# Transposes and router logits per token tile, and the next layer's first steps inside the combine block

**Profiler page.** The page is one execution under the profiler, slowest core; times in us unless marked ns, Lnnn a source line. Parts: engine busy times, 40 slices in busy tenths (PEclk is TensorE's granted clock), DMA queues, the critical chain, the costliest instruction groups (busy, mean ns, idle before and its releaser), DMA issues. The chain is left out here.

```text
span 1187.9 us, 12359 instructions
## 1 busy us (share of the span) xinstructions
PE 1011.3 (85%) x4288; PEld 692.1 (58%) x4289; DVE 641.2 (54%) x941; ACT 518.8 (44%) x886; POOL 249.4 (21%) x188
## 2 busy tenths in 40 slices
PE   2999999997896599999089999999979849999960
PEld 2787676554463466666077866764536527776630
DVE  5784244454323677776449723455361255777736
ACT  6545333536113365564254443345441125556622
POOL 1553213205000211110344331231230010111011
PEclk9999999999898799999588999999989968999985
DMA  5426001200205899993461721211030088999825
GB/s 189 167 96 259 36 19 71 106 1 27 98 1 226 333 348 414 418 418 154 171 221 72 249 80 44 71 36 71 1 124 0 36 322 331 407 410 412 360 83 206
DMA packets 45666, 210.47 MB, mean 177 GB/s; under 512 B 4256, under 2 KB 8608, under 8 KB 29216
## 3 DMA queue, kind: packets, MB, share of 16 engines
q1 hardware_dynamic: 38688, 184.45, 40.2%
q0 software_dynamic: 6912, 25.17, 5.8%
HBM read 171.85 MB, written 37.75 MB: 176 GB/s over the span
## 5 line engine op out<-in xcount | busy, mean ns | idle before, releaser
L1071 POOL TENSOR_TENSOR w_lo<-ring,w_hi 128x512 fp32r<-128x512 f32 x104 | 139.1, 1347 | 264.4 <-ACT w_hi L661 262.9
L1474 DVE TENSOR_TENSOR gu_lo<-w_gu,gu_hi 128x2048 fp32r<-128x2048 f32 x64 | 146.5, 2291 | 87.7 <-ACT gu_hi L1346 87.7
L415 PE MATMUL bank<-hT_hi,w_hi 128*128 128x512 f32 x416 | 175.8, 423 | 9.2 <-ACT conv L661 5.5
L415 PE MATMUL bank<-hT_lo,w_hi 128*128 128x512 f32 x416 | 164.1, 395 | 0.0
L415 PE MATMUL bank<-hT_hi,w_lo 128*128 128x512 f32 x416 | 164.0, 394 | 0.0
L1346 ACT ACTIVATE gu_hi<-w_gu 128x2048 fp32r<-128x2048 f32 x64 | 122.3, 1913 | 75.2 <-PE bank L1243 75.2
L1243 PE MATMUL bank<-w_down,hidT 128*128 128x512 f32 x256 | 115.4, 593 | 1.5 <-ACT hidT L1371 1.5
L1243 PE MATMUL bank<-gu_hi,xT_hi 128*128 128x512 f32 x256 | 105.3, 411 | 6.4 <-DVE xT_lo L1479 6.4
L1234 POOL DMA_INDIRECT xe<-h,idx x32 | 41.9, 1308 | 296.0 <-DVE ye L1541 213.6
L1243 PE MATMUL bank<-gu_hi,xT_lo 128*128 128x512 f32 x256 | 101.9, 398 | 0.0
L1243 PE MATMUL bank<-gu_lo,xT_hi 128*128 128x512 f32 x256 | 101.8, 397 | 0.0
(11 more groups left out here) (242 smaller groups left out, 1665.3 us busy)
## 6 DMA issues: line engine op xcount, KB each, us to landing
w_gu<-in_w_moe SPq DMA_DIRECT2D x64, 1024.0 KB, 11.0
w_down<-in_w_moe SPq DMA_DIRECT2D x32, 1024.0 KB, 7.2
ring<-in_w_in SPq DMA_DIRECT2D x24, 1024.0 KB, 4.8
y<-ye SPq DMA_DIRECT2D x32, 512.0 KB, 5.9
y<-zeros SPq DMA_DIRECT2D x2, 5120.0 KB, 19.9
residual<-arena SPq DMA_DIRECT2D x2, 2048.0 KB, 13.5
ring<-in_w_out SPq DMA_DIRECT2D x4, 1024.0 KB, 4.8
arena<-residual SPq DMA_DIRECT2D x2, 2048.0 KB, 8.0
```

The costliest lines, as they stand in the source:

```text
L415: return pe.matmul(out, lhsT, rhs, start=start, stop=stop, skip_group_check=True)
L1071: pool.tensor_tensor(w_lo[:, n % 2, HALF[part], :], ring[:, slot % 2, HALF[part], at:at + P], w_hi[:, n % 2, HALF[part], :].bitcast(F32), ...
L1474: tt(w_lo[:, part, :], w_gu[:, e % GU_AHEAD, part, :], w_hi[:, part, :].bitcast(F32), ALU.subtract).then_inc(vector.done, vector.step(f"w_ ...
```

**Timings so far.**

| what | us |
|---|---|
| the profiled execution, and its span in the profile | 1190.14, 1187.9 |
| TensorE busy in the span | 1011.3 (85%) |
| VectorE, angle computation in the setup | 6.22 to 11.92 |
| first instruction of the mixers, layer 1 and layer 2 | 19.49 and 594.77 |
| first matmul of the first projection, layer 1 and layer 2 | 27.01 and 605.39 |
| last addition of the output projection in layer 1 | 362.77 to 364.05 |
| first instruction of the experts' block, layer 1 | 367.85 |
| logits plus bias, layer 1 | 381.68 |
| transposes of the first gathered tokens, layer 1 | 395.82 to 397.79 |
| first and last gather issued in the combine, layer 1 | 573.34 and 584.21 |
| DMA from 367.8 to 392.0 | 350 GB/s, busy share 0.89 |

**Reference program.**

```python
for l in range(DEPTH):                       # 2 layers, 512 tokens, width 1024
    h = rms_norm(x, norm_mix_g[l])
    proj = h @ w_in[l]
    ...                                      # four mixers: block attention, SSD, mLSTM, MLA
    x = x + jnp.concatenate([y_a, y_b, y_c, y_d], axis=-1) @ w_out[l]
    h2 = rms_norm(x, norm_ffn_g[l])
    x = x + hier_moe(h2, ...)                # h2 @ w_group (4), h2 @ w_router (16), softmax,
                                             # best group, best two of its experts, 16 experts
return rms_norm(x, final_norm_g)
```

**Change tried.** Three parts. In the mixers' output projection, TensorE transposes each token tile of the normalised h2 and multiplies it with the router weights between the projections of later tiles; ScalarE and VectorE copy the transposed tile between their other work; the logits come out with tokens on partitions. The experts' block loses its transposes, copies and logits. In the setup and in the combine, TensorE transposes h for the layer to come, and SyncE loads its parameters and its first two weight slots. In the setup x is loaded first, and VectorE normalises before it computes the angles. To make room, one expert weight slot is placed in the ring. After the last layer the combine does the same with padding.

```diff
+def load_ahead(sp, A, layer, par, ring, arrived):
+
+    sp.dma_start(par[:, :], A["params"][bass.ds(layer, 1), :, :].rearrange("o p n -> (o p) n")).then_inc(arrived, 16)
+    for n in range(2):
+        width = P if SLOTS[n] in UNITS else 2 * P
+        sp.dma_start(ring[:, n, :, 0:width], A["w_first"][bass.ds(layer, 1), n, :, :, 0:width].rearrange("o p k n -> (o p) k n")).then_inc(arrived, 16)
+
+
+def turn_rows(pe, tensor, vector, bank, h_tm, ident, i):
+
+    pe.wait_ge(vector.done, vector.at(f"h{i}"))
+    for k in range(KD):
+        m = pe.transpose(bank[k][:, i * P:(i + 1) * P], h_tm[:, i, k * P:(k + 1) * P], ident)
+    m.then_inc(tensor.done, tensor.step(f"turn{i}"))
...
             @block.sync
             def _(sp):
+                for i in range(NT):
+                    sp.dma_start(x_tm[:, i, :], A["x"][i * P:(i + 1) * P, :]).then_inc(x_in[i], 16)
+                    if i == 1:
+                        sp.dma_start(const[:, :, :], A["const"]).then_inc(constants_in, 16)
                 sp.dma_start(ccols[:, :], A["ccols"]).then_inc(loaded, 16)
                 sp.dma_start(pos[:, :], A["positions"].partition_broadcast(P).rearrange("p o t -> p (o t)")
                              if len(A["positions"].shape) == 2 else A["positions"]).then_inc(loaded, 16)
+                load_ahead(sp, A, 0, par, ring, ahead_in)
+                sp.wait_ge(ahead_in, 48)
+
+            @block.tensor
+            def _(pe):
+                pe.wait_ge(constants_in, 16)
                 for i in range(NT):
-                    sp.dma_start(x_tm[:, i, :], A["x"][i * P:(i + 1) * P, :]).then_inc(x_in[i], 16)
-                sp.dma_start(const[:, :, :], A["const"]).then_inc(constants_in, 16)
+                    turn_rows(pe, tensor, vector, bank, h_tm, C["ident"], i)
...
             @block.vector
             def _(dve):
+                for i in range(NT):
+                    normalise(dve, scalar, vector, x_tm[:, i, :], h_tm[:, i, :], ms, i)
                 dve.wait_ge(loaded, 32)
...
                 then(dve.scalar_tensor_tensor(turn[:, :], ang[:, :], -1.0, ang[:, :], ALU.mult, ALU.max))
                 then(dve.tensor_scalar(turn[:, :], turn[:, :], -1.0, float(np.pi / 2), ALU.mult, ALU.add), "angles")
-                for i in range(NT):
-                    normalise(dve, scalar, vector, x_tm[:, i, :], h_tm[:, i, :], ms, i)
                 dve.wait_ge(constants_in, 16)
...
-                sp.dma_start(par[:, :], A["params"][bass.ds(layer, 1), :, :].rearrange("o p n -> (o p) n")).then_inc(par_in, 16)
-                for n in range(NSL + 2):
+                for n in range(2, NSL + 2):
                     if n == 2:
                         sp.dma_start(A["residual"].rearrange("(i p) d -> p i d", p=P), x_tm).then_inc(x_kept, 16)
                     if n == 4:
+                        sp.dma_start(w_rt[:, :, :], A["w_router"][bass.ds(layer, 1), :, :, :].rearrange("o p k n -> (o p) k n")).then_inc(router_in, 16)
...
                 def norm(_):
                     for k in range(KD):
-                        for i in range(NT):
-                            m = pe.transpose(bank[k][:, i * P:(i + 1) * P], h_tm[:, i, k * P:(k + 1) * P], C["ident"])
-                        m.then_inc(tensor.done, tensor.step(f"hT{k}"))
                         free[k] = vector, f"hT{k}"
...
+                def turned(i):
+
+                    claim(2 * i, vector, f"flat{i}")
+                    claim(2 * i + 1, vector, f"flat{i}")
+                    pe.wait_ge(vector.done, vector.at(f"h{i}"))
+                    for k in range(KD):
+                        m = pe.transpose(bank[2 * i + k // 4][:, (k % 4) * P:(k % 4 + 1) * P], h_tm[:, i, k * P:(k + 1) * P], C["ident"])
+                    m.then_inc(tensor.done, tensor.step(f"turn{i}"))
+
+                def logits(i):
+
+                    if i == 0:
+                        pe.wait_ge(router_in, 16)
+                    pe.wait_ge(scalar.done, scalar.at(f"flat{i}"))
+                    pe.wait_ge(vector.done, vector.at(f"flat{i}"))
+                    for k in range(KD):
+                        m = mm(bank[0][:, i * NR:(i + 1) * NR], h2T[:, k, i * P:(i + 1) * P], w_rt[:, k, :], k == 0, k == KD - 1)
+                    m.then_inc(tensor.done, tensor.step(f"logits{i}"))
...
+                        if i >= 2:
+                            logits(i - 2)
+                        if i >= 1:
+                            turned(i - 1)
+                    logits(NT - 2)
+                    turned(NT - 1)
+                    logits(NT - 1)
...
                 def norm(_):
-                    act.wait_ge(par_in, 16)
+                    hi(0, 0)
                     for k in range(KD):
-                        if k == KD // 2:
-                            hi(0, 0)
+                        if k == 2:
                             hi(0, 1)
-                        act.wait_ge(tensor.done, tensor.at(f"hT{k}"))
                         act_to(hT_hi[:, k, :], bank[k][:, :], ACT.Identity, f"hT{k}", scale=pcol("g_mix", k))
...
+                def flat(i):
+                    act.wait_ge(tensor.done, tensor.at(f"turn{i}"))
+                    act_to(h2T[:, 0:KD // 2, i * P:(i + 1) * P], bank[2 * i][:, :].rearrange("p (k t) -> p k t", k=KD // 2), name=f"flat{i}")
+
                 def out(_):
                     for i in range(NT):
+                        if i:
+                            flat(i - 1)
                         act.wait_ge(vector.done, vector.at(f"x{i}"))
 
                         root_mean_square(act, scalar, x_tm[:, i, :], h_tm[:, i, :], ms, eps, i)
+                    flat(NT - 1)
...
+                def flat(i):
+                    dve.wait_ge(tensor.done, tensor.at(f"turn{i}"))
+                    dve.wait_ge(scalar.done, scalar.at(f"flat{i}"))
+                    dve.tensor_copy(h2T[:, KD // 2:KD, i * P:(i + 1) * P], bank[2 * i + 1][:, :].rearrange("p (k t) -> p k t", k=KD // 2)).then_inc(vector.done, vector.step(f"flat{i}"))
+
                 def out(_):
                     dve.wait_ge(x_again, 16)
                     dve.wait_ge(gain_in, 16)
@@ -1048,7 +1109,10 @@
                             part = x_tm[:, i, half * 512:(half + 1) * 512]
                             m = dve.tensor_tensor(part, part, bank[2 * i + half][:, :], ALU.add)
                         m.then_inc(vector.done, vector.step(f"x{i}"))
+                        if i:
+                            flat(i - 1)
                         normalise(dve, scalar, vector, x_tm[:, i, :], h_tm[:, i, :], ms, i, g_row)
+                    flat(NT - 1)
...
-        w_gu = sb("w_gu", [P, GU_AHEAD, 2, 2048])
+        w_gu = sb("w_gu", [P, GU_AHEAD - 1, 2, 2048])
+        gu_at = [w_gu[:, slot, :, :] for slot in range(GU_AHEAD - 1)] + [ring[:, :, :, :].rearrange("p a k n -> p a (k n)")]
         w_down = sb("w_down", [P, DOWN_AHEAD, 2048])
         w_hi = sb("gu_hi", [P, 2, 2048], F32R)
         w_lo = sb("gu_lo", [P, 2, 2048], F32R)
-        h2T = w_gu[:, GU_AHEAD - 1, :, :].rearrange("p a n -> p (a n)").rearrange("p (k t) -> p k t", k=KD)
...
-                for k in range(KD):
-                    for i in range(NT):
-                        m = pe.transpose(bank[k][:, i * P:(i + 1) * P], h_tm[:, i, k * P:(k + 1) * P], C["ident"])
-                    m.then_inc(tensor.done, tensor.step(f"hT{k}"))
-                pe.wait_ge(router_in, 16)
-                for k in range(KD):
-                    engine = (scalar, vector)[k % 2]
-                    pe.wait_ge(engine.done, engine.at(f"hT{k}"))
-                    m = mm(bank[0][0:NR, :], w_rt[:, k, :], h2T[:, k, :], k == 0, k == KD - 1)
-                m.then_inc(tensor.done, tensor.step("logitsT"))
-                pe.wait_ge(scalar.done, scalar.at("logitsT"))
-                for i in range(NT):
-                    m = pe.transpose(bank[1][:, i * NR:(i + 1) * NR], logitsT[0:NR, i * P:(i + 1) * P], C["ident"][0:NR, 0:NR])
-                m.then_inc(tensor.done, tensor.step("logits"))
...
-                for k in range(0, KD, 2):
-                    act.wait_ge(tensor.done, tensor.at(f"hT{k}"))
-                    act.activation(h2T[:, k, :], bank[k][:, :], ACT.Copy).then_inc(scalar.done, scalar.step(f"hT{k}"))
-                act.wait_ge(tensor.done, tensor.at("logitsT"))
-                act.activation(logitsT[0:NR, :], bank[0][0:NR, :], ACT.Copy).then_inc(scalar.done, scalar.step("logitsT"))
...
-                for k in range(1, KD, 2):
-                    dve.wait_ge(tensor.done, tensor.at(f"hT{k}"))
-                    dve.tensor_copy(h2T[:, k, :], bank[k][:, :]).then_inc(vector.done, vector.step(f"hT{k}"))
-                dve.wait_ge(tensor.done, tensor.at("logits"))
...
+        ahead_in = ctx.enter_context(nc.semaphore("next_in"))
         with nc.Block() as block:
+            @block.sync
+            def _(sp):
+                load_ahead(sp, A, layer + 1, par, ring, ahead_in)
+                sp.wait_ge(ahead_in, 48)
+
```

(76 more changed lines are left out.)

**Forecast.** It took waits between engines at block borders to bound the change, TensorE setting the pace only between them; 1 + 1 - 1 + 3 + 3 gave 7 us slower, about half, 3 us, was taken: 1188 us, range 1177 to 1198.

**Effect.** The edit cost 1.5% of the run time.

The changed kernel takes 1204.24 us (median of four, 1200.07 to 1207.74) against 1184.56 us: a ratio of 1.0154, 95% interval 1.0129 to 1.0180, some 19.7 us slower. The span of its profile is 16.4 us longer.

What follows compares the result with a forecast made beforehand.

Steps and rivals of the forecast that it cites:

- The side it leaned to: Whole kernel: slower by over 0.3%, given chance 0.40, against 0.32 for within 0.3% and 0.28 for faster.
- The collision of the late expert loads with the first gather: Experts' start: loads begin some 12 us later and meet the first gather, which ran without them before; left at 1 to 3 us per layer.
- its sum of 7 us: Whole kernel: 1 + 1 - 1 + 3 + 3, 7 us slower, of which about half, 3 us, was taken.
- 0 to 2 us slower per layer: Router, transposes and logits moved between projections: bias about 1 us earlier, late expert loads; net 0 to 2 us slower.
- The delay of the last projection: Output projection: two tiles of transposes at 1.4 us and one of logits at 2 us delay it about 5 us.
- the 1 us that the prediction gave: Router: the bias comes only about 1 us earlier per layer.
- gains about 1 us: Border of the layers: 6.43 us of transposes and 3.7 us before them leave the path; after costs, about 1 us gained.
- its 2, 2 and 3 us of costs: Border: tile 3 before the barrier 2 us, early loads beside the first gathers some 2, low-clock projection some 3.
- some 3 us: Border, first projection: without transposes just before it, part runs at 1.2 GHz, costing some 3 us.
- pays 3 us: Last combine: gains nothing and pays 3 us for padding.
- 3 us slower: Setup: block ends some 5 us later, against 7 us of transposes saved and a low-clock first projection; 3 us slower.
- The way to the other side: Whole kernel: clock stays high and loads cost nothing, each border gives 3 to 5 us; about 1176 us.

**Why the prediction was wrong.**

The prediction was 1188 us, 1177 to 1198; the kernel takes 1204.24 us against 1184.56. The side it leaned to was right, and most mechanisms were named. Three steps failed. At the border of the layers it took 10 us of transposes and waiting off the path, and only 3.4 us came off; the border was forecast 1 us faster and is 5 us slower. The collision of the late expert loads with the first gather was left at 1 to 3 us per layer and is over 4. And its sum of 7 us was then halved without a row that asked for it. The two profiled spans differ by 16.4 us.

**The main cause.** The change moves transfers from times in which little or nothing waited for the DMA engines to times in which an engine waits for a gather. It does so twice. The experts' first weights used to run under the 14 us of bare transposes and logits (DMA share 0.97); with those gone from the block, the store of h2 and the first weights start at the bias (382.51 instead of 368.36 us), and the first gather and the first weights both arrive late. In the kernel before, with nothing changed but these transfers held until the logits were done, the time from the bias to the first expert's hidden product grew by 4.2 and 4.7 us, and the kernel took 1192.20 us against 1185.00. That covers the whole loss of this stretch in the changed kernel (4.5 and 3.8 us). And the next layer's 1.5 MB now run beside the combine's gathers, which with their additions take 19.3 us instead of 16.6 in each layer. In the changed kernel with these loads taken back to the start of the mixers they took 16.5 and 16.4 us, and with the loads held until the last addition 16.8 and 16.3 us. Together this is 8.3 + 5.4 = 13.7 of the 16.4 us. The Trainium skill says on the page "DMA: Bandwidth & Descriptors", section "Issuing engines are not separate DMA queues", that transfers begun by the scalar, sync or gpsimd engine run on the same 16 DMA engines and interleave. The trace agrees: a gather issued by GpSimd lands 8.5 us after its issue beside SyncE's loads (DMA share 1.01) and 4.5 us without them (0.39).

**The router part: "0 to 2 us slower per layer".** It is about 3.2 us: with the transposes and logits inside the output projection and all else as before, the kernel took 1191.33 us against 1185.00. The delay of the last projection was put at 5 us and measured 3.5. Behind it 4.6 us per layer were gained, which would have left a profit of 1.1 us, near the 1 us that the prediction gave. What was under-sized is the collision of the late loads with the first gather: the prediction wrote that it exists and left it 1 to 3 us, and it is 4.4 us. It could have been sized from the profile of the kernel before: 2 MB of store and 3 MB of weights at 350 GB/s are 15 us (an estimate), the routing from bias to gather takes 9.7 us, so 5 us stand out.

A part of the gain was lost to TensorE's clock, which the prediction priced only at the projections. Behind the last addition, in layer 1, the granted clock was 0.50: a tile's transposes took 1.95 us and its logits 3.57 us, against 1.07 and 1.86 us right behind the last projection, at 1.00. For the last tile that is 2.6 us on the way to the bias (an estimate from these four durations); no run kept the clock up there.

**The border: "gains about 1 us".** It loses about 5 us in layer 1: 2.7 us in the combine, 0.8 us ahead of its first gather, 1.5 us from the last normalise to the end of the next first projection. The prediction took the 6.4 us of transposes and the 3.7 us before them off the path; less its 2, 2 and 3 us of costs that is 3 us of gain and not the 1 us it wrote. But after the barrier ScalarE and SyncE only begin 3.2 and 4.4 us after GpSimd, and splitting weights and h before the first product takes another 4.0 us, so the start came only 3.4 us sooner (7.17 instead of 10.62 us behind GpSimd's first instruction). With only the loads early it came after 9.61 us and with only the transposes early after 9.55 us, about 1 us sooner each. Against that stand 2.1 us of the last tile's transposes before the barrier, and 2.9 us in the projection. This last term, "some 3 us" for the low clock, was right: 14 of its 24 matmuls ran in a window with a granted clock of 0.50, which is 1.2 GHz, after 8.3 us without a TensorE instruction; with the transposes put back right before it, the granted clock was 1.00 and it took 5.74 us instead of 8.62. The Trainium skill, page "TensorE: Matmul & The Clock Gate", section "Part 1: The HAM clock gate", says that the array's idle state is 1.2 GHz and that activity lifts it; here the trace agrees, with 0.50 after the silence and 1.00 behind the transposes.

**The last combine: "pays 3 us".** It pays 2.6 us of collision up to the last addition and 1.4 us from the last normalise to the end, for weights that no layer reads.

**The setup: "3 us slower".** It costs 0.6 us. The block ended 2.2 us later, not 5; x was asked for first, and ScalarE began on it at 4.19 instead of 7.55 us. The mixers then began their first projection 1.3 us sooner than before, and the low clock took 1.9 us back (7.65 instead of 5.76 us).

**The way to the other side: 1176 us if the clock stays high and the loads cost nothing.** Neither held: the first projection began at 0.50 in both layers, and the loads cost 13.7 us in the two collisions.

What stays open: the medians differ by 19.7 us and the spans by 16.4. The two profiled executions took 1190.14 and 1207.74 us, each above its kernel's median, and the untouched stretch of the mixers varies by up to 5 us between traces. How much of the border's loss interacts with the router part was not tried: alone, the router part costs 6.3 us; the router part with early loads costs 15.7 us, with early transposes 16.1 us, with both 19.7 us, each with an uncertainty of 2 to 5 us. The border part without the router part was not run.

**What to carry to other kernels.**

Before work is taken out of a stretch, look at what runs under it: if a transfer does, the stretch shrinks only if the transfer can start earlier as well. Bytes loaded ahead are free only where the DMA engines are idle and nobody waits for a gather; the idle place here was the output projection (DMA share 0.00 in both kernels), where no run put a load, and not the combine. Work of TensorE that seems bare before a projection may be what brings its clock up, so price a move with the projection at the low clock behind it.

**What the runs showed of the hardware that was not expected.**

At the start of layer 2, where the loop jumps back, the engines resume at different times: in the changed kernel GpSimd at 606.99, ScalarE at 610.17, SyncE at 611.43 us; in the kernel before GpSimd at 594.77, SyncE at 595.04, TensorE at 598.50 us. The idle time of ScalarE and TensorE there is put down to "issue". At the first entry, without a jump, ScalarE, GpSimd and SyncE of the changed kernel start within 0.1 us of each other (21.72 to 21.77 us). The cause was not isolated.

In the kernels whose combine has a SyncE program, the time from the last expert's hidden product to the combine's first gather is 14.7 to 15.0 us, in the others 13.7 to 14.2 us; this was not isolated either.

At the start of an execution the windows can mislead. The first entry of the granted clock in the trace of the kernel before lies at 23.84 us, and a window ahead of it is given as 1.00. The matmuls themselves show the low level there: the first transposes, from 19.60 us on, start 0.213 us apart up to 23.7 us and 0.109 us apart behind it, and those at the border of the layers start 0.213 us apart at 0.50 and 0.109 us apart at 1.00. The Trainium skill, page "TensorE: Matmul & The Clock Gate", section "Part 1: The HAM clock gate", calls 1.2 GHz the default state; the spacing of these first transposes agrees.
